# RWKV sequence in 64x64 blocks with stacked rows, and two cache copies queued at its start

**Trace summary.** One profiled execution on the slowest core, in us unless ns is written; L12 is line 12 of the kernel. 1 busy time (PEld: TensorE's weight loads), 2 busy tenths in 40 slices (PEclk: granted clock), 3 DMA queues, 4 the chain that ended last, 5 costly groups with the idle time before them and its releaser, 6 DMA issues. The chain is left out here.

```text
span 2820.8 us, 57975 instructions
## 1 busy us (share of the span) xinstructions
PE 2507.6 (89%) x24330; PEld 2239.9 (79%) x24330; DVE 1257.8 (45%) x1932; ACT 903.7 (32%) x1396; POOL 185.8 (7%) x276
## 2 busy tenths in 40 slices
PE   3978989898999689999959789898989996899998
PEld 3868879676999477999858689795769985769998
DVE  4454443343666543333344644423436664433333
ACT  1432012443333443322124320125433334432221
POOL 0012110110011000000000220101001110000000
PEclk9989779999999899999979897799999998999999
DMA  4200613248223159565231007122482230686561
GB/s 142 75 17 4 218 46 102 77 128 292 71 81 92 34 133 257 187 222 206 83 115 60 18 4 228 57 88 69 143 284 72 84 95 19 159 231 224 191 229 63
DMA packets 267506, 345.53 MB, mean 122 GB/s; under 512 B 32116, under 2 KB 225878, under 8 KB 265656
## 3 DMA queue, kind: packets, MB, share of 16 engines
q1 hardware_dynamic: 245384, 328.13, 37.0%
q10 hardware_dynamic: 21856, 13.63, 1.8%
HBM read 322.65 MB, written 102.68 MB: 151 GB/s over the span
## 5 line engine op out<-in xcount | busy, mean ns | idle before, releaser
L411 PE MATMUL ps<-x_hi,w_hi 128*128 128x272 f32 x2304 | 685.7, 298 | 47.8 <-DVE w_lo L391 40.6
L411 PE MATMUL ps<-x_hi,w_lo 128*128 128x272 f32 x2304 | 676.6, 294 | 0.0
L411 PE MATMUL ps<-x_lo,w_hi 128*128 128x272 f32 x2304 | 675.2, 293 | 0.0
L411 PEld LDWEIGHTS ps<-x_hi,w_hi 128*128 128x128 f32 x2304 | 446.1, 194 | 59.7 <-issue 36.6
L391 DVE TENSOR_TENSOR w_lo<-ring,w_hi 128x1024 fp32r<-128x1024 f32 (+4 forms) x194 | 254.4, 1327 | 467.0 <-ACT w_hi L381 446.3
L411 PEld LDWEIGHTS ps<-x_lo,w_hi 128*128 128x128 f32 x2304 | 446.3, 194 | 0.9
L411 PEld LDWEIGHTS ps<-x_hi,w_lo 128*128 128x128 f32 x2304 | 445.3, 193 | 0.0
L381 ACT CAST w_hi<-ring 128x1024 fp32r<-128x1024 f32 (+4 forms) x194 | 214.1, 1126 | 173.8 <-PE ps L447 57.4
L460 PE MATMUL ps<-w_hi,x_hi 128*128 128x256 f32 (+1 forms) x480 | 136.6, 284 | 14.5 <-DVE x_lo L2777 14.5
L460 PE MATMUL ps<-w_hi,x_lo 128*128 128x256 f32 (+1 forms) x480 | 137.0, 285 | 0.0
L460 PE MATMUL ps<-w_lo,x_hi 128*128 128x256 f32 (+1 forms) x480 | 136.0, 283 | 0.0
(11 more groups left out here) (383 smaller groups left out, 4554.6 us busy)
## 6 DMA issues: line engine op xcount, KB each, us to landing
ring<-in_w_in_dram SPq DMA_DIRECT2D x44, 1024.0 KB, 5.5
ring<-in_w_in_dram SPq DMA_DIRECT2D x62, 512.0 KB, 4.1
c_rows<-in_cache_c_kv_dram SPq DMA_DIRECT2D x40, 768.0 KB, 14.4
out_c_kv_sample_dram<-in_cache_c_kv_dram SPq DMA_DIRECT2D x16, 1524.0 KB, 17.1
pages_early<-in_cache_b_k_dram SPq DMA_DIRECT2D x80, 256.0 KB, 3.6
pages_early<-in_cache_b_v_dram SPq DMA_DIRECT2D x80, 256.0 KB, 6.9
c_rows<-in_cache_c_kv_dram SPq DMA_DIRECT2D x32, 384.0 KB, 10.9
pages_more<-in_cache_b_k_dram SPq DMA_DIRECT2D x32, 256.0 KB, 3.8
```

Of the source, the lines that this page charges most:

```text
L411: last = pe.matmul(o[:, half, 0:HALF], self.w[w][:, i % 2, k, c * P:(c + 1) * P], self.x[x][:, k, half * HALF:(half + 1) * HALF], start=(k ...
```

**Starting point.**

| what | value |
|---|---|
| time before, median of 3 runs | 2815.02 us (2813.82 to 2821.51) |
| the profiled execution, span | 2820.8 us |
| TensorE matmul busy, share of the span | 2507.6 us (89%) |
| VectorE, ScalarE, GpSimd busy | 1257.8, 903.7, 185.8 us |
| sequence of layer 0, from its first state read to the last sample store's issue | 288.1 to about 409 us |
| sequence of layer 1, first state read | 1690 us |
| busy TensorE in the 30 us from 1690, 1720 and 1750 | 29.74 us each, at a granted clock of 0.73 |

**Reference program.**

```
def step(s, inp):
    r_t, k_t, v_t, w_t, kk_t, a_t = inp
    s = (s * w_t[:, :, None, :]
         - jnp.einsum('bhij,bhj->bhi', s, kk_t)[..., None] * (kk_t * a_t)[:, :, None, :]
         + v_t[..., None] * k_t[:, :, None, :])
    return s, jnp.einsum('bhij,bhj->bhi', s, r_t)
```

**Patch.** The rows of k and b are laid on the two partition halves of one tile (X), the values and u on those of another (UV), so that a chunk's state update takes one matmul of 128 rows per head where there were two of 64. The state of a pair is kept as 128x64 without the zero blocks, and the mask on its update goes. Scores are made and masked per chunk (64x64 blocks, upper mask 64x64) where they were made per 128 tokens. The sample states are kept without zero blocks (two samples side by side) in four buffers, their decay is applied before the update (on GpSimd), and transposing back and update add up in one bank. All four state loads are queued first, then both caches' copies, then the stores of the sample states. In the transposing block ahead of the sequence, the k and b tiles are made per 64-token chunk. Core of the diff (removed lines, which stand above, and declarations are left out):

```diff
+            pe.wait_ge(al_done, 3)
+            pe.wait_ge(be_done, 2)
+            for ck in range(NCHUNK):
+                u, q, t = 5 + ck, ck % 2, slice(ck * CHUNK, (ck + 1) * CHUNK)
+                pe.wait_ge(tr_taken, u - 1)
+                for j in range(4):
+                    for src, at_half in ((k_, q), (b2, 1 - q)):
+                        i = pe.matmul(ps[64 * at_half:64 * at_half + 64, u % 2, j * P:(j + 1) * P], src[:, j, t], e.ident[:, :],
+                                      start=True, stop=True)
+                i.then_inc(tr_mm, 1)
+            u = 5 + NCHUNK
+            pe.wait_ge(tr_taken, u - 1)
+            pe.wait_ge(be_done, 4)
+            for j in range(4):
+                for kind in range(2):
+                    for hh in range(2):
+                        R, row = slice(64 * hh, 64 * hh + 64), 64 * hh + 32 * kind
+                        i = pe.matmul(ps[row:row + 32, u % 2, j * HD:(j + 1) * HD], keys_s[R, kind, j, :], e.ident[R, R], start=True, stop=True)
+            i.then_inc(tr_mm, 1)
...
+            for ck in range(NCHUNK):
+                u = 5 + ck
+                a.wait_ge(tr_mm, u + 1)
+                a.copy(X[:, ck // 2, ck % 2, :], ps[:, u % 2, :]).then_inc(tr_taken, 1)
+            u = 5 + NCHUNK
+            a.wait_ge(tr_mm, u + 1)
+            a.copy(bks, ps[:, u % 2, 0:4 * HD].rearrange("p (j n) -> p j n", j=4)).then_inc(tr_taken, 1)
...
+                if m < P:
+                    v.tensor_copy(vs[:, :], ps[0:m, i5 % 2, :]).then_inc(vt_done, 1)
+                else:
+                    v.tensor_copy(UV[0:64, 0, i5, :], ps[0:64, i5 % 2, :])
+                    v.tensor_copy(UV[64:P, 1, i5, :], ps[64:P, i5 % 2, :]).then_inc(vt_done, 1)
...
+            v.wait_ge(al_done, 3)
+            v.wait_ge(be_done, 2)
+            for kind, src in enumerate((b2, k_)):
+                v.tensor_tensor(keys_s[:, kind].rearrange("p j (b t) -> p j b t", t=4), src[:, :, SEQ:NT].rearrange("p j (b t) -> p j b t", t=4),
+                                pc[:, :, 8:16].unsqueeze(3).to_broadcast([P, 4, 8, 4]), ALU.mult).then_inc(be_done, 1)
...
+                    to = slice(64 * (1 - q), 64 * (1 - q) + 64) if u < 8 else slice(64 * (i % 2), 64 * (i % 2) + NDEC)
+                    last = pe.matmul(values_side(u)[0][to, i * HD:(i + 1) * HD], xt[Q, f], y[Q, i * HD:(i + 1) * HD],
                                      start=True, stop=True)
...
+            for p in range(NP):
+                sp.dma_start(SN[:, p], e.L["state_a_wkv"][:, 2 * p:2 * p + 2].rearrange("b h i j -> (h i) b j")).then_inc(s_in[p], 16)
+            e.keep_cache(sp, 1)
+            e.keep_cache(sp, 0)
+            for p in range(NP):
+                sp.wait_ge(so_done, p + 1)
+                e.store(sp, e.O["a_wkv_sample"][e.l][:, 2 * p:2 * p + 2].rearrange("b h i j -> (h i) b j"), SO[:, :, :], s_stored)
             sp.wait_ge(f_done, 1)
+            e.store(sp, e.O["a_wkv_prompt"][e.l, 0].rearrange("h i j -> i h j"), fin[:, :].rearrange("i (h j) -> i h j", j=HD))
             e.stores_done(sp)
+            sp.wait_ge(s_stored, 16 * NP)
...
+            def scores(ck):
+                if ck:
+                    pe.wait_ge(at_done, ck)
+                q, t = ck % 2, slice(ck * CHUNK, (ck + 1) * CHUNK)
+                for p, hh in HEADS:
+                    for src, half in ((kap, q), (b2, 1 - q)):
+                        last = pe.matmul(ps[rows(half), AT_BANK + hh, p * CHUNK:(p + 1) * CHUNK], src[rows(hh), p, t], rho[rows(hh), p, t],
+                                         start=True, stop=True)
                 last.then_inc(at_mm, 1)
...
+                pe.wait_ge(t_done, p + 1)
                 pe.wait_ge(gm_done, p + 1)
                 if p:
+                    pe.wait_ge(so_done, p)
+                else:
+                    pe.wait_ge(da_done, 1)
+                for b in range(4):
+                    for kind in range(2):
+                        for hh in range(2):
+                            row = 64 * hh + 32 * kind
+                            last = pe.matmul(ps[row:row + 32, X_BANK, 0:HD], gm[p % 2][:, 2 * kind + hh, b, :], SS[p % 2][:, b, hh * HD:(hh + 1) * HD],
+                                             start=(b == 0), stop=(b == 3 and kind == 0), skip_group_check=True)
                 last.then_inc(du_mm, 1)
...
+            def sample_values(p):
+                pe.wait_ge(du_done, p + 1)
+                if p == 0:
+                    pe.wait_ge(da_done, 1)
+                    pe.wait_ge(v_done, 1)
+                for hh in range(2):
+                    row = 64 * hh + 32
+                    last = pe.matmul(ps[row:row + 32, X_BANK, 0:HD], ats[rows(hh), p, :], USV[rows(hh), p, :], start=False, stop=True,
+                                     skip_group_check=True)
+                last.then_inc(dy_mm, 1)
...
+                pe.wait_ge(sd_done, p + 1)
+                pe.wait_ge(bm_done, p + 1)
+                pe.wait_ge(dy_done, p + 1)
+                for b in range(4):
+                    pe.matmul(ps[:, X_BANK, b * P:(b + 1) * P], SD[p % 2][:, b, :], e.ident[:, :], start=(b == 0), stop=False,
+                              is_transpose=True, skip_group_check=True)
                 for hh in range(2):
+                    last = pe.matmul(ps[rows(hh), X_BANK, :], USV[rows(hh), p, :], bkm[p % 2][rows(hh), :, :], start=False, stop=True,
+                                     skip_group_check=True)
                 last.then_inc(x_mm, 1)
...
+            scores(0)
             sample_scores()
+            turn_in(0)
             for ck in range(NCHUNK):
                 tile, q = ck // 2, ck % 2
+                t, to = slice(ck * CHUNK, (ck + 1) * CHUNK), rows(1 - q)
                 pe.wait_ge(s_done, ck + 1)
+                for p, hh in HEADS:
+                    last = pe.matmul(ps[to, U_BANK + hh, p * HD:(p + 1) * HD], g1[rows(hh), p, t], ST[rows(hh), p, :], start=True, stop=True)
                 last.then_inc(u_mm, 1)
+                if ck:
+                    pe.wait_ge(y_done, ck)
+                for p, hh in HEADS:
+                    pe.matmul(ps[rows(hh), Y_BANK, p * CHUNK:(p + 1) * CHUNK], ST[rows(hh), p, :], rho[rows(hh), p, t],
+                              start=(p == 0), stop=False, skip_group_check=True)
+                if ck + 1 < NCHUNK:
+                    scores(ck + 1)
                 if q == 0 and tile:
+                    sample_writes(tile - 1)
+                pe.wait_ge(u_done, ck + 1)
+                for p, hh in HEADS:
+                    f = slice((2 * p + hh) * HD, (2 * p + hh + 1) * HD)
+                    last = pe.matmul(ps[rows(hh), S_BANK, p * HD:(p + 1) * HD], X[:, tile, q, f], UV[:, q, tile, f], start=True, stop=True)
+                last.then_inc(s_mm, 1)
+                pe.wait_ge(at_done, ck + 1)
+                for p, hh in HEADS:
+                    h = 2 * p + hh
+                    last = pe.matmul(ps[rows(hh), Y_BANK, p * CHUNK:(p + 1) * CHUNK], UV[:, q, tile, h * HD:(h + 1) * HD], at[ck % 2][:, h, :],
+                                     start=False, stop=True, skip_group_check=True)
+                last.then_inc(y_mm, 1)
+                if q == 0:
                     sample_reads(tile)
                 else:
+                    sample_values(tile)
+                    if tile + 1 < NP:
+                        turn_in(tile + 1)
+            sample_writes(NP - 1)
             pe.wait_ge(s_done, NCHUNK + 1)
+            pe.wait_ge(u_done, NCHUNK)
             for p in range(4):
...
             def take_out(p):
+                a.wait_ge(x_mm, p + 1)
                 if p:
+                    a.wait_ge(s_stored, 16 * p)
+                a.copy(SO[:, :, :], ps[:, X_BANK, :].rearrange("p (b n) -> p b n", b=8)).then_inc(so_done, 1)
+
...
+            take_in(0)
+            for ck in range(NCHUNK):
+                tile, q = ck // 2, ck % 2
+                if q == 0 and tile:
+                    take_y(tile - 1)
+                    take_in(tile)
                     take_out(tile - 1)
+                a.wait_ge(y_mm, ck + 1)
+                a.copy(ya[:, :, ck * CHUNK:(ck + 1) * CHUNK], ps[:, Y_BANK, 0:256].rearrange("p (a t) -> p a t", a=4)).then_inc(y_done, 1)
+            take_y(NP - 1)
+            take_out(NP - 1)
             a.wait_ge(f_mm, 1)
...
+            def masked_scores(ck):
+                v.wait_ge(at_mm, ck + 1)
+                if ck >= 2:
+                    v.wait_ge(y_mm, ck - 1)
+                v.tensor_tensor(at[ck % 2][:, :, :].rearrange("p (a hh) t -> p hh a t", hh=2), two_banks(slice(0, P), AT_BANK),
+                                K["upto"][:, :].unsqueeze(1).unsqueeze(1).to_broadcast([P, 2, 4, CHUNK]), ALU.mult).then_inc(at_done, 1)
+
...
                 tile, q = ck // 2, ck % 2
+                to = rows(1 - q)
                 v.wait_ge(u_mm, ck + 1)
```

(210 more changed lines are left out.)

163 lines of the change are left out of this document (18 added, 145 removed).

**Forecast.** TensorE bounds the sequence, with a stall behind the caches' copies: 29 us less per layer, minus 6 us paid back in the transposing block, leaves 23 per layer, 46 in all: 2769 us, range 2738 to 2795 (8 chances in 10).

**Outcome.** Faster: a run takes 3.4% less time than it did.

The changed kernel takes 2723.41 us (median of 4 runs, 2720.16 to 2727.71) against 2815.53 us before: a ratio of 0.9662, with a 95% interval of 0.9642 to 0.9682, so 92 us less, about 46 us per layer. The profiled execution spans 2718.6 us (2820.8 us before).

The account below looks back on a forecast made before the run.

Parts of the forecast that it names:

- what bounds the sequence: In each layer's sequence TensorE was taken as the limit, busy all the time, 122 us per layer before the change.
- the stall: TensorE waits at chunk 4 until about 345 us, as sample-state stores queue behind both caches' copies, ending near 343 us.
- 3.5 chunks and a tail, 35 us: Sequence work left after the stall: from about 345 us to the end at 380 us, not 409.
- The price of 6 us: TensorE's time per sequence chunk at full clock: 3.7 us, with the sample work about 6; at half clock 12.
- alone, 55 to 90 us: Length of a layer's sequence if the stores of sample states did not stand behind the caches' copies.
- the block ahead: Transposing block before the sequence: eight half-width matmuls each for the chunks pay back some 6 us per layer.
- The way to the other side: Small blocks and stall hold half clock, 15 us per later chunk, sequence end unchanged, plus 6 us per layer: 2827 us; slower 0.03.

**Why the prediction was right in its direction and wrong in its size.**

**The main cause.** The kernel gained because the RWKV sequence, which TensorE bounds, needs far less of TensorE's time in smaller blocks, most of them 64x64, without the zero halves of the states. With the caches' copies left out of both kernels, the change takes the time from 2821.43 to 2655.02 us: 166 us, 83 us per layer. In both of these runs TensorE is busy for all of the 10 us from 310 to 320 us. In the kernel before, the reads of the samples' states start with these lines in two pairs that follow each other:
```profile
304.69 1.95 PE L1214 MATMUL ps<-pa,state_s 128*128 128x4 f32 x16
...
334.86 1.95 PE L1214 MATMUL ps<-pa,state_s 128*128 128x4 f32 x16
```
So two chunks with the sample work of one pair of heads took 30.2 us, and without copies the new kernel takes 8.24 us for the same. By the starts of TensorE's groups, 16.7 us of the 30.2 were the prompt's and 13.4 the samples'; of the 8.24 us it is 5.2 and 3.0 us. So the change saves about as much in the samples' work as in the prompt's. The number of matmul records did not fall (217 in the 30.2 us, 241 in the 8.24 us): each holds TensorE for less time, and a part of that is the clock, told below.

The copies then cost the changed kernel 2723.41 - 2655.02 = 68 us, 34 us per layer, where they had cost nothing before (2821.43 us without them, 2817.6 us with them). The remainder, 166 - 68 = 98 us, is the measured gain of 92 us but for the few microseconds by which the medians differ from run to run.

**Right: what bounds the sequence, and the stall.** The forecast was that the caches' copies, queued ahead of the first store of sample states, would end near 343 us, and that TensorE would stall at the fifth chunk until about 345 us. ScalarE's second copy of finished sample states, which waits for that store, started at 344.56 us, and TensorE stood still for 20.7 us in layer 0. With ScalarE's wait for that store removed the kernel took 2697.97 us, 25.4 us less; with 3 MB of the copies put behind the store it took 2703.79 us, and the stall shrank to 10.4 us. In the copies' own rate, 314 to 328 GB/s, 3 MB are 9 to 10 us. The Trainium skill's page "DMA: Bandwidth & Descriptors" (section "Queues, rings and completion order") says that each DMA engine takes the descriptors of a queue in ring order; the trace agrees, with a first store of 256 KB that took 35.9 us to land and later ones near 2.7 us.

**Wrong: what is left after the stall.** The step that failed is the term "3.5 chunks and a tail, 35 us" between the end of the stall and the issue of the last sample store, which the forecast put at 380 us. It was sized at twice what it took: from ScalarE's copy at 344.56 us the last store is only 16.9 us away, at 361.45 us. Behind it is the price of a chunk with its sample work, estimated at 6 us at full clock and 12 at half: without the copies two chunks with all their sample work took 8.24 us, 4.1 us each. At that price 3.5 chunks are 14.4 us; the about 4 us that TensorE spent at half clock after the stall add some 2, by an estimate, and nothing is left for a tail.

The price of 6 us was wrong in all its parts. The sixteen matmuls over 128 rows of a chunk were counted as double, but eight of them took 0.51 to 0.57 us. Eight 64x64 blocks, taken at 0.47 us from the kernel before, took 0.39 us. A chunk without sample work so takes 1.55 + 0.51 + 0.57 = 2.6 us where the estimate had 3.7. The sample work of a pair was put near 5 us and took 3.0 us (reads 0.6, transposing back and writing 1.6, the rest 0.8). So "alone, 55 to 90 us" was too long as well: without the copies the sequence took 44.2 us from its start to the next stage. The Trainium skill's page "TensorEngine Tiling (Array Packing)" (section "Available Configurations") lists 128x64 as two tiles and 64x64 as four independent ones. By that alone blocks over 128 rows would take twice as long; in these rows they take 1.3 to 1.5 times as long, and the measurement decides.

**Wrong in part: the block ahead.** Eight chunks of half-width transposes ahead of the sequence were priced at 6 us per layer more; the sequence started 2.2 us later in layer 0 (289.4 against 287.2 us), and from the end of layer 0's sequence to the start of layer 1's it took only 0.5 us longer than before.

**The sum.** Forecast: 29 us less in the sequence and 6 us more ahead of it, 23 us per layer. Measured in the profiled executions: 50.3 and 53.2 us less in the two layers' sequences. Layer 0 gained 48 us where 23 were forecast; of the 25 us between, 18 are the term after the stall.

**The way to the other side did not come.** It was that small blocks and the stall would hold the clock at half, with 15 us per chunk. The changed kernel ran at a granted clock of 1.00 from 300 to 320 us and from 350 to 360 us. It was at half, 1.2 GHz, in its first 9 us (0.59 from 290 to 300 us), in the stall and for about 4 us behind it. It was the older kernel whose clock suffered more: in the first pair it fell to half after 16 records of matmuls with 4 columns, some records into the 32-row ones, and stayed there from 308.1 to 324.8 us. With those 32-row matmuls filled up to 128 rows the older kernel took 2783.07 us, 34.5 us less. So part of the 166 us comes from the clock: the 34.5 us that this edit gave back, and by an estimate no more than 67 us (8 pairs of heads in two layers, with half of 16.7 us each). The exact share was not separated, as the edit did not remove every half-clock stretch.

**What stays open.** Of the copies' 34 us per layer the stall explains 12.7 us. The other 21 us go with waits of TensorE for which the profile names no releaser (8.0 us in layer 0, 11.6 us once the stall is gone), and with half clock after them: 0.66 from 320 to 330 us in the run without ScalarE's wait. These waits vanish with the copies, so they need the copies in flight. The trace's DMA packets point to TensorE's instruction loads. The queue that the profile calls "instruction" brings packets of 16,384 bytes, about one for 130 matmul records in both kernels (7 for 909 in layer 0's sequence before, 8 for 1,044 after). In layer 0 of the changed kernel such packets ended at 304.14, 311.89 and 319.12 us, and TensorE went on at 305.75, 313.18 and 320.48 us. So it is with all 20 such waits of over 1 us in both layers of the changed kernel and of its two variants that keep all the copies: each ends 0.9 to 1.6 us after the end of such a packet. The forecast had no term for them; in the changed kernel they come before the stall, whose end the store sets, so there they hardly show in the time. Once the stall is gone, layer 0's eight packets take 52.1 us from the first to the last, and without copies 30.8 us; the difference, 21.3 us, is near the 64.9 - 44.2 = 20.7 us by which the sequences differ. The packets themselves took about 1 us each in either run, so they started late; why is not shown. And as a slower TensorE would also call for them later, this fits and is no proof: no run here changed the loads alone. The Trainium skill's page "Runtime: NRT & Kernel Launch" (section "Instruction fetch mechanics") says that an engine's instructions are refilled in 16 KiB blocks by a DMA queue of its own, and that this is mostly hidden. The size of the packets in the trace agrees; if these waits are such refills, they were not hidden beside the copies.

**What to carry to other kernels.**

Price small matmuls from rows of the same shape, rows by columns, and not by doubling with the contraction: eight fp32 blocks of 64 columns took 0.39 to 0.47 us over 64 rows and 0.51 to 0.57 us over 128. When a stage gets faster, look at which transfers it had outrun: copies that were free under a 127 us sequence cost 34 us per layer under one of 44 us, and a store that frees a buffer should not stand behind megabytes in the same queue. A wait that is off the critical path in the kernel before (here ScalarE for a store) has to be costed again at the new speed.

**What the runs showed of the hardware that was not expected.**

- Filling 32-row matmuls with zero rows up to 128 made the older kernel faster by 34.5 us, with the same number of matmuls and columns: the half-clock stretch of the first pair shrank from 16.7 us (308.1 to 324.8) to 3.4 us (308.1 to 311.5).
- TensorE waited 1.5 to 4.4 us at a time, with no releaser in the profile, when it ran many short matmuls while the DMA engines were full: 8.0 and 8.4 us in the two layers here, none without the copies. Each wait ended 0.9 to 1.6 us after a packet of 16,384 bytes on the instruction queue. The kernel before, with 103 matmul records from 300 to 310 us under the same copies where the changed kernel has 222, has no such wait in its list.
